# A two-block transformer kernel: first mixer's output projection in two halves with the norm chains beside them, second mixer's gate tiles inside its attention

## The diff under test

`w_out0` is computed for x and then for the context, in tiles of 256 columns, so its eight weight tiles are loaded and split twice. The norms of the two halves and the second norms get PSUM banks of their own (`pt_bank`, two score banks, `o_bank`) and a ring of four squares, `sqr2`. The norm chain of x stands step by step beside the context's output tiles, and that of the context beside the eight q tiles; the k tiles come after all q tiles. The operand step is cut into four pieces of two slices. In layer 1 the z tiles are computed at every second fill place of the attention and copied raw to `ZB`; Silu, product and split follow after the attention, and the first `w_out1` tile waits for them slice by slice. Some buffers change places in memory.

```diff
@@ -142,12 +142,13 @@
         V2 = slab("V2", 6, [4, D])
         ZH, ZL = slab("ZH", 8, [DT, 2 * T], F32R), slab("ZL", 6, [DT, 2 * T], F32R)
         Y2 = slab("Y2", 12, [DT, 2 * T])
-        QB = slab("QB", 10, [DT, T])
-        KB = slab("KB", 11, [GQ_KV, 2 * T])
-        VB = slab("VB", 11, [4, GQ_KV * GQ_HD], F32, SLAB // 2)
-        BH, BL = slab("BH", 8, [DT, T], F32R), slab("BL", 9, [DT, T], F32R)
-        YB = slab("YB", 12, [DT, T])
-        W3H, W3L = slab("W3H", 6, [2, DT, T], F32R), slab("W3L", 3, [2, DT, T], F32R)
+        QB = slab("QB", 8, [DT, T])
+        KB = slab("KB", 9, [GQ_KV, 2 * T])
+        VB = slab("VB", 9, [4, GQ_KV * GQ_HD], F32, SLAB // 2)
+        BH, BL = slab("BH", 6, [DT, T], F32R), slab("BL", 7, [DT, T], F32R)
+        YB, ZB = slab("YB", 12, [DT, T]), slab("ZB", 13, [DT, T])
+        W3H, W3L = slab("W3H", 10, [2, DT, T], F32R), slab("W3L", 3, [2, DT, T], F32R)
+        sqr2 = slab("sqr2", 5, [4, T])
 
         def psum(name):
             return ctx.enter_context(nc.psum_tensor(name, [P, 512], F32))
...
@@ -262,16 +265,29 @@
 
             return {"H": H, "L": L, "wide": wide, "ops": ops}
 
-        def new_norm(n_in, W):
+        def new_norm(n_in, W, bank=None):
             n = n_norm[0]
             n_norm[0] += 1
-            return {"n": n, "inv": 1.0 / n_in, "w": W}
+            return {"n": n, "inv": 1.0 / n_in, "w": W, "bank": bank or sum_bank, "own": bank is not None}
 
         def new_sq(N, k, src, tts, K):
-            m = n_sq[0]
-            n_sq[0] += 1
-            N["m"] = n_sq[0]
+            count = n_sq2 if N["own"] else n_sq
+            m = count[0]
+            count[0] += 1
+            N["m"] = count[0]
             return {"N": N, "k": k, "src": src, "tts": tts, "K": K, "m": m}
+
+        def own_sq(N, k, src, after):
+
+            s = new_sq(N, k, src, N["w"] // P, DT)
+            s["after"] = after
+            steps.append(("sqa", s))
+            own_late.append(s)
+            assert len(own_late) <= 4
+
+        def own_sums():
+            while own_late:
+                steps.append(("sqmm", own_late.pop(0)))
 
         def sq_step(N, k, src, K=DT, after=None, kind="sq"):
 
@@ -309,21 +325,25 @@
             steps.append(("gain", {"k": k, "src": src, "gain": gain, "H": H, "L": L, "after": after, "op": n_op[0],
                                    "hi": n_hi[0], "pos": n_split[0]}))
 
-        def shift_step(N, layer, st, src, H, L):
+        def shift_step(N, layer, st, src, H, L, pos=None):
 
             first = n_op[0]
             n_op[0] += DT
             n_hi[0] += DT
-            steps.append(("shift", {"N": N, "layer": layer, "st": st, "src": src, "H": H, "L": L, "op0": first,
-                                    "hi0": n_hi[0] - DT, "u0": n_u[0], "pos": n_split[0]}))
+            for k in range(0, DT, 2):
+                steps.append(("shift", {"N": N, "layer": layer, "st": st, "src": src, "H": H, "L": L, "op0": first,
+                                        "hi0": n_hi[0] - DT, "u0": n_u[0], "pos": n_split[0] if pos is None else pos,
+                                        "k0": k}))
             n_u[0] += DT
 
-        def post_step(N, layer, st, y, res, k):
+        def post_step(N, layer, st, y, res, k, g):
             n_res[0] += 1
-            steps.append(("post", {"N": N, "layer": layer, "st": st, "y": y, "res": res, "k": k, "res_n": n_res[0]}))
+            steps.append(("post", {"N": N, "layer": layer, "st": st, "y": y, "res": res, "k": k, "g": g,
+                                   "res_n": n_res[0]}))
             return n_res[0]
 
         lin_sq = [None]
+        n_sq2, own_late = [0], []
         n_norm, n_sq, n_bc, n_op, n_hi, n_u, n_res, n_gate, n_half = ([0] for _ in range(9))
 
         units = []
@@ -708,32 +728,49 @@
             lin_step("z_2", t, DT, True, W2, 2 * T, ("zgate", Q2, ZH, ZL))
             if t == 0:
                 sub_apply(DA_HEADS - 1)
-        NY = new_norm(D, 2 * T)
-        for t in range(8):
-            lin_step("w_out0", t, DT, True, operand(ZH, ZL), 2 * T, ("act", Y2))
-            sq_step(NY, t, Y2[:, t, :], DT, ("g", n_lin[0] - 1), "late")
-        rt_step(NY)
-
-
-        NQ = [new_norm(D, T), new_norm(D, T)]
+        NY = [new_norm(D, T, pt_bank), new_norm(D, T, sc_bank[0])]
+        NQ = [new_norm(D, T, o_bank), new_norm(D, T, sc_bank[1])]
         ops3 = []
 
-        def add_y(st, ks):
+        def out_half(st, t):
+
+            half = slice(st * T, (st + 1) * T)
+            lin_step("w_out0", t, DT, True, operand(ZH[:, :, half], ZL[:, :, half]), T, ("act", Y2[:, :, half]))
+            own_sums()
+            own_sq(NY[st], t, Y2[:, t, half], ("g", n_lin[0] - 1))
+
+        def add_y(st, k):
             res = XC if st else X2
-            for k in ks:
-                r = post_step(NY, 0, st, Y2[:, k, st * T:(st + 1) * T], res, k)
-                sq_step(NQ[st], k, res[:, k, :], DT, ("res", r))
-            if ks[-1] == DT - 1:
-                rt_step(NQ[st])
+            r = post_step(NY[st], 0, st, Y2[:, k, st * T:(st + 1) * T], res, k, g_out[st])
+            own_sq(NQ[st], k, res[:, k, :], ("res", r))
 
         def norm_q(st):
             bc_step(NQ[st])
-            shift_step(NQ[st], 1, st, XC if st else X2, W3H, W3L)
+            shift_step(NQ[st], 1, st, XC if st else X2, W3H, W3L, out_pos)
             ops3.append([n_op[0] - DT + k + 1 for k in range(DT)])
 
-        bc_step(NY)
-        add_y(0, range(DT))
-        norm_q(0)
+        def beside(i, st):
+
+            if i == 0:
+                rt_step(NY[st])
+            elif i == 1:
+                bc_step(NY[st])
+            elif i < 5:
+                for k in range(3 * (i - 2), min(DT, 3 * (i - 1))):
+                    add_y(st, k)
+            elif i == 5:
+                rt_step(NQ[st])
+            elif i == 6:
+                norm_q(st)
+
+        for t in range(8):
+            out_half(0, t)
+        g_out = [n_lin[0] - 1]
+        out_pos = n_split[0]
+        for t in range(8):
+            out_half(1, t)
+            beside(t, 0)
+        g_out.append(n_lin[0] - 1)
         W3x = operand(W3H, W3L, False, ops3[0])
         q_norms = [new_norm(P, T) for _ in range(GQ_HEADS)]
         k_norms = [new_norm(P, 2 * T) for _ in range(GQ_KV)]
@@ -752,21 +789,15 @@
             finish(late)
             return {"sq": lin_sq[0], "N": q_norms[t], "g": n_lin[0] - 1, "t": t}
 
-        for t in range(2):
+        for t in range(8):
             late = q_tile(t)
-        finish(late)
-        late = None
-        add_y(1, range(DT))
-        norm_q(1)
+            own_sums()
+            beside(t, 1)
         W3 = operand(W3H, W3L, True, ops3[1])
-        for t in range(2, 6):
-            late = q_tile(t)
         for t in range(GQ_KV):
             lin_step("k_3", t, DT, True, W3, 2 * T, ("qk3", KB, ("qk_g", 1), k_norms[t]))
             finish(late)
             late = {"sq": lin_sq[0], "N": k_norms[t], "t": None}
-        for t in range(6, 8):
-            late = q_tile(t)
         finish(late)
         for t in range(GQ_KV):
             bc_step(k_norms[t])
@@ -793,9 +824,21 @@
                              "head": h, "first": True, "last": True, "evac": ("copy", QB[:, h, :], T)})
             return made
 
-        attention([c for h in range(GQ_HEADS) for c in head_gq(h)], lambda: None)
-        heads_3 = len(groups)
-        feat8("z_3", W3x, ("zgate", QB, BH, BL))
+        fills_3 = [0]
+
+        def fill_gq():
+            t, part = divmod(fills_3[0], 2)
+            fills_3[0] += 1
+            if part == 0:
+                lin_step("z_3", t, DT, True, W3x, T, ("act", ZB))
+
+        unit_gq, bc_gq = len(units), n_bc[0]
+        attention([c for h in range(GQ_HEADS) for c in head_gq(h)], fill_gq)
+        for t in range(8):
+            n_z[0] += 1
+            rot_uses.append(("z", n_z[0]))
+            steps.append(("zgate", {"t": t, "z": n_z[0], "slot": len(rot_uses) - 1, "g": lin_of["z_3", t], "w": T,
+                                    "silu": n_z[0] - DT, "raw": ZB, "O": QB, "H": BH, "L": BL}))
         NZ = new_norm(D, T)
         for t in range(8):
             lin_step("w_out1", t, DT, True, operand(BH, BL), T, ("act", YB))
@@ -803,7 +846,7 @@
         rt_step(NZ)
         bc_step(NZ)
         for k in range(DT):
-            last_res = post_step(NZ, 1, 0, YB[:, k, :], X2, k)
+            last_res = post_step(NZ, 1, 0, YB[:, k, :], X2, k, stage_last["w_out1"])
         splits = [t for t in tiles if t["kind"] == "split"]
         assert n_norm[0] <= 40
         done_groups = seen_rt = seen_bc = seen_c = 0
...
@@ -973,6 +1016,8 @@
                         first, final = kk == 0, kk == s["kts"] - 1
                         if new:
                             pe.wait_ge(op_ready, op["ops"][kk])
+                        if s["stage"] == "w_out1" and s["t"] == 0:
+                            pe.wait_ge(gate_used, s["z"] - DT + kk + 1)
```

(65 more changed lines are left out.)

## What the kernel has to compute

```python
def second_block(x, c, ctx, ...):
    xc = ctx
    for i in range(2):
        shift, scale, gate = adaln(c, ada_w[i], ada_b[i])           # and cshift, cscale, cgate of c_ctx
        h = rms_norm(x, pre_g[i]) * (1.0 + scale) + shift
        hc = rms_norm(xc, pre_g[i]) * (1.0 + cscale) + cshift
        ...
        x = x + gate * rms_norm(y, post_g[i])
        if i == 0:
            xc = xc + cgate * rms_norm(yc, post_g[i])
    return x

def diff_attention_mixer(h, hc, ...):      # layer 0: for x and for the context
    ...                                    # o: differential attention, normed for each head
    return (o * jax.nn.silu(gate)) @ w_out

def gqa_mixer(h, hc, ...):                 # layer 1: x only; gate = z
    q = rms_norm(q, qk_g[0]); k = rms_norm(k, qk_g[1])      # for each head, then rope on q and k
    o = sweep_attention(q, k_all, v_all)                    # 8 heads of 128, 2 key/value heads
    return (o * jax.nn.silu(z)) @ w_out
```

## Where the time went without the edit

| | |
|---|---|
| median of 3 runs | 1499.88 us (1496.51 to 1500.72) |
| profiled execution | 1500.68 us, span 1498.9 us, mean granted TensorE clock 0.909 |
| TensorE matmul busy (PE) | 1275.4 us, 85% |
| VectorE busy (DVE) | 811.5 us, 54% |
| ScalarE busy (ACT) | 588.0 us, 39% |
| GpSimd busy (POOL) | 53.6 us, 4% |
| one `w_lo` split, VectorE, from 1080 us on | mean 1223 ns |
| one `w_hi` split, ScalarE, from 1080 us on | mean 1045 ns |

### One profiled run, no edit

How to read it: one execution, slowest core, us unless ns; L and a number is a source line. 1 busy time by engine, 2 the same in 40 slices (tenths; PEclk the granted TensorE clock), 3 DMA queues, 4 the chain that set the end, 5 groups by cost and what they waited for, 6 DMA issues and landing times.

```text
span 1498.9 us, 22118 instructions
## 1 busy us (share of the span) xinstructions
PE 1275.4 (85%) x8336; PEld 1115.4 (74%) x8336; DVE 811.5 (54%) x1600; ACT 588.0 (39%) x1045; POOL 53.6 (4%) x57
## 2 busy tenths in 40 slices
PE   3899998987976798999998989997767898796896
PEld 3899887887965797988887968893334676684586
DVE  3565544558736855565665444427774432654553
ACT  3674345342211243433333335625433222353442
POOL 0000000001112000000000000000000000010000
PEclk9899999998987899999999979997887999587998
DMA  6254443332321252378855712320000122021020
GB/s 228 94 175 157 133 146 112 135 117 89 106 71 57 87 188 95 127 281 283 302 209 200 290 52 99 100 98 15 1 1 0 64 85 76 28 84 58 1 85 29
DMA packets 46810, 170.80 MB, mean 114 GB/s; under 512 B 5201, under 2 KB 5841, under 8 KB 46065
## 3 DMA queue, kind: packets, MB, share of 16 engines
q1 hardware_dynamic: 46080, 165.58, 32.3%
q0 software_dynamic: 624, 3.80, 0.7%
HBM read 168.31 MB, written 1.05 MB: 113 GB/s over the span
## 4 chain that ended last, share of the span: by engine, by line
PE 65%; issue 14%; DVE 12%; ACT 4%; POOL 0%; ACTq 0%; DVEq 0%; POOLq 0%
PE lin L976 15%; PE lin L977 14%; PE lin L978 14%; PE sum_bank L1032 4%; PE o_bank L1080 3%; PE lin L990 3%; PE lin L992 2%; PE lin L991 2%; PE sum_bank L1045 2%; DVE stat L1587 1%; DVE w_lo L1360 1%; ACT w_hi L1184 1%; PE score L1103 1%; PE score L1008 1%; PE score L1060 1%
## 5 line engine op out<-in xcount | busy, mean ns | idle before, releaser
L1360 DVE TENSOR_TENSOR w_lo<-w_raw,w_hi 128x1024 fp32r<-128x1024 f32 (+1 forms) x264 | 319.5, 1213 | 325.7 <-ACT w_hi L1184 301.5
L1184 ACT CAST w_hi<-w_raw 128x1024 fp32r<-128x1024 f32 (+1 forms) x264 | 270.4, 1037 | 160.7 <-PE lin L978 128.5
L976 PE MATMUL lin<-XH,w_hi 128*128 128x256 f32 x448 | 134.1, 299 | 1.1 <-DVE w_lo L1360 0.7
L1032 PEld LDWEIGHTS sum_bank<-ones,sqr 128*128 128x128 f32 x528 | 83.3, 234 | 66.8 <-ACT sqr L1213 59.0
L977 PE MATMUL lin<-XL,w_hi 128*128 128x256 f32 x448 | 131.3, 293 | 0.0
L978 PE MATMUL lin<-XH,w_lo 128*128 128x256 f32 x448 | 131.1, 293 | 0.0
L1032 PE MATMUL sum_bank<-ones,sqr 128*128 128x2 f32 x528 | 83.0, 275 | 56.2 <-ACT sqr L1213 49.6
L976 PE MATMUL lin<-NH,w_hi 128*128 128x256 f32 x416 | 120.4, 289 | 0.0
L977 PE MATMUL lin<-NL,w_hi 128*128 128x256 f32 x416 | 117.7, 283 | 0.0
L978 PE MATMUL lin<-NH,w_lo 128*128 128x256 f32 x416 | 117.7, 283 | 0.0
L976 PEld LDWEIGHTS lin<-XH,w_hi 128*128 128x128 f32 x448 | 90.7, 202 | 4.9 <-issue 4.8
(11 more groups left out here) (325 smaller groups left out, 3110.9 us busy)
## 6 DMA issues: line engine op xcount, KB each, us to landing
w_raw<-in_ada SPq DMA_DIRECT2D x48, 512.0 KB, 5.5
w_raw<-in_w_out SPq DMA_DIRECT2D x24, 512.0 KB, 3.3
w_raw<-in_gate SPq DMA_DIRECT2D x22, 512.0 KB, 6.1
w_raw<-in_up SPq DMA_DIRECT2D x22, 512.0 KB, 3.8
w_raw<-in_ffn_out SPq DMA_DIRECT2D x16, 512.0 KB, 4.1
w_raw<-in_q SPq DMA_DIRECT2D x16, 512.0 KB, 3.3
w_raw<-in_z SPq DMA_DIRECT2D x16, 512.0 KB, 3.3
w_raw<-in_k SPq DMA_DIRECT2D x10, 512.0 KB, 3.3
```

Of the source, the lines that this page charges most:

```text
L976: nc.tensor.matmul(bank[:, 0:W], wh, moving(H, kk), start=first, stop=False)
L1032: last = nc.tensor.matmul(sum_bank[:, 2 * tt:2 * tt + 2], sqr[:, s["m"] % 2, tt * P:(tt + 1) * P], ones[:, 0:2], start=(s["k"] == 0 and tt ...
L1184: scal.copy(w_hi[:, i % HL, 0:n], raw[:, tile["i"] % RAW, 0:n]).then_inc(w_hi_ready, 1)
L1360: vec.tensor_sub(w_lo[:, i % HL, 0:n], raw[:, tile["i"] % RAW, 0:n], w_hi[:, i % HL, 0:n].bitcast(F32)).then_inc(w_lo_ready, 1)
```

## On the chip

New time over old: 1.0257, so slower.

The changed kernel takes 1537.41 us (median of 8 runs, 1533.02 to 1540.40); the kernel before took 1498.09 us in runs beside it. The ratio is 1.0257, with a 95% interval of 1.024 to 1.0275. The eight runs lie in two groups, four from 1533.0 to 1535.3 us with a mean granted clock of 0.902 to 0.904 and four from 1539.5 to 1540.4 us with 0.894 to 0.896, and the profiled execution (1533.45 us, span 1531.7 us) is like the first four.

What follows compares the result with a forecast made beforehand. Bound by TensorE while tiles follow each other, otherwise by a serial chain. Projection: 48 - 1 - 26 + 5 = 26 us, less some 4, gains 22; attention net zero: 1479 us, 8 times in 10 between 1466 and 1490.

Steps and rivals of the forecast that it cites:

- the price of the attention: Second mixer's attention: z tile, split and copy lengthen each head from 5.8 to 7.4 to 8.4 us, 13 to 21 us more.
- the gain of the norm chains: First mixer's output projection to its q and k tiles: both norm chains beside tiles, 22 us net gain.
- busy 78%: Second mixer's attention before the change: TensorE already 78% busy, with a loop of 5.8 us a head.
- The gating behind the attention: Last attention copy to first output tile: gatings and last value products remain, about 15 us instead of 32.2, 17 us less.
- two gaps between tiles: Norm chains of x and context after the first output projection: 22.1 and 25.8 us, 47.9 us of waiting in all.
- 26 us of new waits: Projection and q/k tiles: 6 us wait before q, 6 before k, about 14 of stretched tiles.
- the 5 us that the prediction expected of a higher clock: Two q tiles at half clock after the norm chain of x: 11.6 us come down to 6.6.
- The strongest way to the other side: In-order VectorE and ScalarE queues return half the chain time, attention at 9 us a head: about 1506 us; slower, chance 0.03.

## Looking back

### Why the prediction was wrong

**The outcome.** The forecast was 1479 us; the kernel takes 1537.41, where it took 1498.09 before. The main cause is the second mixer's z tiles inside its attention: with them put back behind it, all else as changed, the kernel took 1507.08 us. The rest is the first mixer's projection with the norm chains beside it, which alone costs about 7 us (1507.08 against 1500.13 for the kernel before, measured beside it). Two steps of the prediction failed, and each accounts for nearly half of the miss of 58 us: the price of the attention (41.3 us more where 13 to 21 were counted) and the gain of the norm chains (6.5 us lost where 22 were to be won).

**The attention's price: the first failing step.** The prediction took 7.4 to 8.4 us per head instead of 5.8. Those figures fit two loads taken side by side: on TensorE 78% of 5.8 us and a tile of 2.9, and 5.8 us of the loop with a split and a copy added. The head takes 10.8 us, more where the clock was low, and the attention 41.3 us more. The two loads stand in series. ScalarE's copy of the raw z tile waits for TensorE's product; the cast of a later weight tile stands behind the copy; VectorE's remainder of that weight waits for the cast; and the reciprocal of the next block, whose exponential was ready for 5.8 us, stands behind the remainder. VectorE waited 42.9 us ahead of these remainders in eight heads. When only the raw copy was moved to the next fill place, so that the cast no longer stood behind the product, the head fell from 10.8 to 8.9 us and the kernel by 20 us, to 1517.14 us. The other 3.14 us per head are the product itself, 3.1 us long: it stands in TensorE's queue between the value products and the transposes that the next scores follow. With the "busy 78%" of TensorE the prediction had an average; its idle time was 1.1 us a head, in one piece, with no room for a tile of 3.1 us. Some 3 us of the loss in the profiled execution go with the clock: with the z tiles inside as the only change the attention took 84.8 us at a granted clock of 0.96, here 87.8 us at 0.91.

The Trainium skill, page "TensorE: Matmul & The Clock Gate", opening table, gives ScalarE and VectorE a strict first-in, first-out queue. The trace agrees: the ready reciprocal stayed behind a remainder that waited 5.21 us.

**The gating behind the attention.** The forecast was 15 us from the last copy of the attention to the first output tile instead of 32, and it is 14.97 instead of 32.17. This step was right.

**The norm chains: the second failing step.** The prediction took two gaps between tiles, 22.1 and 25.8 us, for waiting that could be hidden, less 26 us of new waits. But in these gaps TensorE was busy for 12.1 and 16.7 us. In the second gap two whole q tiles ran (7.3 us, from 1313.28 us on), so the products were away for 16.1 us and not for 25.8; the rest of the busy time is sums of squares and broadcasts, with a granted clock of 0.61 in the first gap and 0.56 in the second until the q tiles began, and that work stays. Over the whole section TensorE was idle for only 19.6 us before; the busy time is 119.13 us in both kernels. At that busy time no more than 19.6 us could be gained; the 5 us that the prediction expected of a higher clock didn't show in it. All the waits after, 26.1 us, are about what the prediction had counted as new ones. Hence +6.5 us where -22 was forecast.

**Why the new waits are there.** Each piece of the chain was placed behind a tile in the common order, so VectorE came to it only after copy, cast and remainder of that tile, and TensorE met the broadcast before its next tile. With the z tiles behind the attention, VectorE's diagonal formed one place earlier and one superfluous wait taken away (the first sum of each norm waited for readers of a bank that it no longer uses), the stretch from the context's first output tile to the last k tile fell from 118.5 to 105.8 us in the profiled executions, 11.4 of the 12.7 us being idle time of TensorE, and the kernel from 1507.08 to 1498.75 us. The superfluous wait alone (6.7 us in the trace) was worth 0.8 us, which isn't clear of the noise. So the order of the handshakes is shown as a cause; that a still better one would make the change pay was not tried.

**The clock.** In the stretch from the context's first output tile to the last k tile TensorE's granted clock is 0.81 of the full 2.4 GHz, with places at 1.2 GHz behind the waits (0.50 from 1316 to 1320 us). Products of constants in five of the waits brought it to 0.88, and the stretch lost 2.8 us, the kernel none (1509.12 against 1507.08). So no run shows the clock as more than a small part of the loss in this stretch; what the added products cost in the queue is in these numbers too. The Trainium skill, page "TensorE: Matmul & The Clock Gate", Part 1, says that TensorE is throttled by default and that activity releases it; the rise to 0.88 agrees.

**The strongest way to the other side.** The prediction named one, in-order queues that delay splits with heads of 9 us, at 1506 us and with a chance of 0.03. It was the right mechanism, and the attention came out worse than named. The chance was far too small for it: both parts rested on work fitting into gaps, and no queue had been followed through one whole head.

**What stays open.** Why the runs of the changed kernel spread over 7 us (1533.02 to 1540.40) isn't known. Run alone the two parts cost about 7 and 27 us, together 37 to 39: 4 to 6 us are between. In the profiled executions most of this lies in the attention, which took 38.3 us more with the z tiles inside alone (granted clock 0.96), 1.5 us less with the projection's change alone (1.00) and 41.3 us more with both (0.91); why the clocks differ isn't known. How the 7 us of the projection divide between its narrower tiles, the order of the k tiles and the chains wasn't tried.

### What to carry to other kernels

Before work is put "beside" a chain, write down the queue of every engine for one period and follow who stands behind whom: a tile brings its product, its evacuation and the preparation of a later tile, and if the evacuation stands ahead of the preparation, all four come in series with the chain. Idle time is to be read as pieces between neighbours in the queue, not as a share, and a gap in one kind of instruction is not a wait: take the busy time out of it first, and look which instructions it was. Where a hand-over can't be avoided, place the producing half one step earlier than the consuming half.

### What the runs showed of the hardware

The granted clock can be held up by products whose results are thrown away (0.81 to 0.88 over 116 us), and the kernel gained nothing by it (1509.12 against 1507.08 us). The same attention of eight heads, with no tiles in it, ran from its first exponential to its last copy in 46.6 us at a granted clock of 0.93 and in 45.0 us at 1.00.
